# Weight transfers issued in two halves of the partitions

## The edit

Each slab is issued as two transfers, first the rows of partitions 0 to 63 and then those of 64 to 127. Both raise the slot's semaphore by 16, so a round of a slot counts 32. The waits for free slots, the order of the slabs, the ring and the layout of the weights stay. The input x, the small tables and the output are transferred as before.

```diff
         def arrived(name, i):
             at = place[name, i]
-            return slab_in[at % RING], 16 * (at // RING + 1)
+            return slab_in[at % RING], 2 * 16 * (at // RING + 1)
...
                 if at >= RING:
                     sp.wait_ge(*read_by[at - RING])
-                sp.dma_start(ring[:, at % RING, 0:width], weights[name][i]).then_inc(slab_in[at % RING], 16)
+                for half in range(2):
+                    part = slice(half * (P // 2), (half + 1) * (P // 2))
+                    sp.dma_start(ring[part, at % RING, 0:width], weights[name][i][part, :]).then_inc(slab_in[at % RING], 16)
```

## The program it belongs to

```python
mod = silu(c) @ w_ada + b_ada
shift1, scale1, gate1, shift2, scale2, gate2 = split(mod, 6)
u = rms_norm(h, g_mix) * (1 + scale1) + shift1
qa, ka, va, q_lat, kv_lat, gpre_a, gpre_b = split(u @ w_in)
y_a = sliding_window_gqa(qa, ka, va, ...) @ w_br_a
y_b = latent_attention(q_lat, kv_lat, ..., w_q_up, w_kv_up, ...) @ w_br_b
h = h + gate1 * ((sigmoid(gpre_a) * y_a + sigmoid(gpre_b) * y_b) @ w_out)
u = rms_norm(h, g_ffn) * (1 + scale2) + shift2
h = h + gate2 * ((silu(u @ w_ffn_gate) * (u @ w_ffn_up)) @ w_ffn_down)   # D_FF = 2816
```

## Where the time went without the edit

| | us |
|---|---|
| median of 3 runs | 264.11 (263.37 to 267.24) |
| profiled execution, slowest core's time | 264.34 |
| span of its slowest core (core 5) | 262.6 |
| spans of the eight cores | 259.8 to 262.6 |
| TensorE matmul busy | 198.1 (75%) |
| VectorE busy | 87.4 (33%) |
| ScalarE busy | 53.7 (20%) |
| SyncE's DMA queue | 85.20 MB in 13254 packets, 96.2% of 16 engines' span |
| HBM read | 85.16 MB, 325 GB/s over the span |
| share of DMA in the chain that ended last | 59% |

### Profiler output for the unedited kernel

One profiled execution on the slowest core, in us unless ns is written; L12 is line 12 of the kernel. 1 busy time (PEld: TensorE's weight loads), 2 busy tenths in 40 slices (PEclk: granted clock), 3 DMA queues, 4 the chain that ended last, 5 costly groups with the idle time before them and its releaser, 6 DMA issues.

```text
span 262.6 us, 2340 instructions; the slowest of 8 cores (259.8 to 262.6 us)
## 1 busy us (share of the span) xinstructions
PE 198.1 (75%) x907; PEld 77.3 (29%) x907; DVE 87.4 (33%) x190; ACT 53.7 (20%) x101; POOL 3.2 (1%) x16
## 2 busy tenths in 40 slices
PE   0799849899999899999347484895665766667665
PEld 0333414343234344565011121231111212212124
DVE  1159968530416658990341203110100020100004
ACT  1356422342652142220200004100000010100000
POOL 3000000000000000000000000000000000000000
PEclk9999997999999999999959998699999999999999
DMA  6999999999999999999999999999999999999982
GB/s 153 296 338 345 336 352 337 350 335 348 344 339 337 318 322 328 351 348 337 354 326 327 361 343 343 343 326 326 343 347 334 352 337 338 338 352 337 339 286 70
DMA packets 13535, 85.57 MB, mean 326 GB/s; under 512 B 1648, under 2 KB 2192, under 8 KB 4947
## 3 DMA queue, kind: packets, MB, share of 16 engines
q1 hardware_dynamic: 13254, 85.20, 96.2%
q10 hardware_dynamic: 270, 0.22, 0.3%
HBM read 85.16 MB, written 0.26 MB: 325 GB/s over the span
## 4 chain that ended last, share of the span: by engine, by line
DMA 59%; PE 30%; SPq 4%; DVE 3%; ACT 3%; issue 1%; ACTq 0%
PE bank L758 14%; DMA ring<-w_out 13%; DMA ring<-w_ada 12%; DMA ring<-w_ffn_up 12%; DMA ring<-w_down_end 11%; DMA ring<-w_down 11%; SPq L315 3%; PE bank L850 2%; PE bank L851 2%; PE bank L905 1%; PE bank L963 1%; PE bank L964 1%; PE bank L999 1%; DVE junk L553 1%; PE bank L827 1%
## 5 line engine op out<-in xcount | busy, mean ns | idle before, releaser
L758 PE MATMUL bank<-ring,u 128*64 128x512 f32 (+2 forms) x288 | 64.6, 569 | 19.8 <-DMA ring<-w_ffn_up 10.3
L553 DVE CUSTOM_DVE_ANT_0 junk<-ring,csilu,lane 128x1024 f32<-128x1024 f32 x32 | 41.0, 1283 | 16.6 <-DMA ring<-w_ada 16.1
L758 PEld LDWEIGHTS bank<-ring,u 128*64 128x64 f32 x288 | 23.4, 140 | 58.0 <-issue 18.9
L758 PE MATMUL bank<-ring,fT 128*64 128x512 f32 (+1 forms) x136 | 21.6, 450 | 10.0 <-DMA ring<-w_down 9.6
L735 DVE TENSOR_TENSOR sg<-sg,bank 128x512 f32<-128x512 f32 (+1 forms) x3 | 1.9, 644 | 51.9 <-ACT sg L530 51.9
L758 PE MATMUL bank<-ring,csb 128*64 128x512 f32 x64 | 15.5, 605 | 0.0
L758 PEld LDWEIGHTS bank<-ring,fT 128*64 128x64 f32 x136 | 8.0, 136 | 22.9 <-DMA ring<-w_down 11.8
L532 ACT ACTIVATE fT<-bank 128x512 f32<-128x512 f32 (+1 forms) x3 | 1.7, 563 | 63.6 <-PE bank L1057 63.6
L758 PE MATMUL bank<-ring,oAT 128*64 128x512 f32 x16 | 5.5, 823 | 7.4 <-DMA ring<-w_br 7.2
L765 PE MATMUL bank<-V,ones 1*128 1x512 f32 x4 | 3.7, 1089 | 7.9 <-DMA V<-in_rows 7.9
L395 ACT ACTIVATE u<-u,mod,gs 128x512 f32<-128x512 f32 x8 | 6.5, 814 | 14.7 <-DVE gs L560 14.7
(11 more groups left out here) (189 smaller groups left out, 191.0 us busy)
## 6 DMA issues: line engine op xcount, KB each, us to landing
ring<-w_ada SPq DMA_DIRECT2D x16, 1024.0 KB, 20.8
ring<-w_down SPq DMA_DIRECT2D x9, 1024.0 KB, 30.3
ring<-w_gate SPq DMA_DIRECT2D x8, 1024.0 KB, 26.1
ring<-w_ffn_gate SPq DMA_DIRECT2D x8, 1024.0 KB, 33.1
ring<-w_ffn_up SPq DMA_DIRECT2D x8, 1024.0 KB, 33.7
ring<-w_ga SPq DMA_DIRECT2D x4, 1024.0 KB, 17.7
ring<-w_gb SPq DMA_DIRECT2D x4, 1024.0 KB, 16.4
ring<-w_br SPq DMA_DIRECT2D x4, 1024.0 KB, 25.1
```

The lines of the kernel that those rows point to most:

```text
L553: product = nc.vector.tensor_tensor_reduce(out=junk[:], in0=w[:, n * D:(n + 1) * D], in1=csilu[:], scale=1.0, scalar=bcol[:, b_at + at + k ...
L758: last = mm(dst[half * T:(half + 1) * T, 0:n], left, w[:, half * n:(half + 1) * n], start=start, stop=stop)
```

## Expected

Weight traffic was taken to bound the kernel almost everywhere. To 264.1 us it added 1.7 us for completions, nothing for issues or the uneven end, and stated about 265.5 us, range 260 to 278 us.

## On the chip

New time over old: 1.4265, so slower.

The changed kernel takes 378.24 us (median of 4 runs, 374.77 to 381.14) against 264.11 us; the ratio is 1.4265, with a 95% interval of 1.4184 to 1.4346. The ratio is taken from the runs in which neither half of the chip's cores was in its slower state, for the changed kernel 379.40 and 374.77 us, and so is not the quotient of the two medians. The change makes the kernel 43% slower, 114 us.

What follows compares the result with a forecast made beforehand.

Steps and rivals of the forecast that it cites:

- What bounds the kernel: Almost everywhere: weight traffic, DMA engines 100% busy from 12 to 250 us; only the stream's rate, start or end matters.
- the 86 more issues are off the path: In the ramp four issues took 7.64 us while their 4 MB needs about 12 us; later slots hold the queue back.
- 86 more completions cost about 1.7 us in all: In the weight stream, extra small completion packets at an estimated 0.02 us each, 86 x 0.02 = 1.7 us.
- the number of rows stays, so what each engine must carry stays too: In the weight stream, an unchanged row count leaves each engine's load unchanged; no time was added for it.
- The strongest way to the other side: Over 240 us of stream, engines writing one half share ways: 340 to 320 GB/s, about 279 us; no separate chance.
- the 0.33 for slower: For the whole kernel, the chance given to its becoming slower by over 2%.

## Looking back

### Why the prediction was wrong

The main cause of the 114 us is the set of partitions that each transfer writes: 64 neighbouring ones, in one half of the on-chip memory, in place of all 128. The stream of weights then runs at about 228 GB/s and not at 340, from the first slab to the last, and the kernel waits for that stream. It is shown by one kernel that kept the changed kernel's number of transfers, its rows, their sizes and its reads from HBM, and only let the 64 rows of a transfer go to every second partition over all 128: it took 267.8 us, where the kernel before took 265.3 in the same session and the changed kernel takes 378.2. With that its stream ran at 336 to 345 GB/s. Whether being in one half or being neighbours is what costs was not separated.

- What bounds the kernel: right. The prediction held that the DMA engines are the limit almost throughout and that only the rate of the stream can move the end. After the change 85.2 MB at 228 GB/s give 374 us of the 378, with the DMA engines busy for 99.5% of the span.
- That the 86 more issues are off the path: right. SyncE issued four slabs of the ramp in 7.49 us, against 7.64 before. Its queue has 12% of the chain that ended last, but those are issues of up to 4 us each that are held back while the engines work off what is queued; nowhere do the engines run dry before the end.
- That 86 more completions cost about 1.7 us in all, from a guess of 0.02 us each: the size was about right. With every second partition the kernel has them all and takes 2.5 us more than the kernel before; that is one run. Its completion packets took 9 ns each, so the 1376 added ones are 0.8 us over 16 engines. The sum that was built on this term is added up wrong, 264.1 + 1.7 being 265.8 and not 265.5 us; nothing hangs on it.
- That "the number of rows stays, so what each engine must carry stays too", and with it the rate: this is the step that failed. What an engine carries stayed; how fast it delivers depends on the partitions that the transfers write. A row of 8 KB took 576 ns in the mean, not 387. The sum counted rows per engine and put at nothing where they go, which was 114 us.
- The strongest way to the other side named what was changed, the writes into one half, and as its mechanism two engines that share a way into the on-chip memory. It priced that at 340 to 320 GB/s and 279 us. The runs bear out the first, and the price was far off: 15 us, where it is 114. The mechanism fits the time of a row, whose median went from 309 to 585 ns, but it isn't shown. No number stood behind the 320, and the range ended at 278 us, below the price of this rival, which had a part in the 0.33 for slower. The condition also lasts: one core ran at 230 GB/s for 240 us before it came to 306 and then 333. The kernel before gave a price for full sharing that wasn't used: its median row took 309 ns, so by my estimate two that take turns need about 618 ns for a row each, and 16 engines of 8 KB in 618 ns are 212 GB/s, near the 228 measured.

The Trainium skill, page "SBUF — State Buffer", section "Door 1: The DMA port swizzle (why `[64,N]` ≈ `[32,N]`)", states that partitions 0 to 63 are reached through 8 of the 16 DMA ports and 64 to 127 through the other 8, with about 218 GB/s as the limit of either half. The trace comes near that figure, a little above it: 222 to 242 GB/s. By the port table of that section of the Trainium skill a transfer to partitions 32 to 95 would reach all 16; with such a transfer for half of the rows (the rest in two of 32 rows) the stream came to only 242 to 250 GB/s and the kernel to 359.0 and 372.6 us, against 269.5 for the kernel before beside it, so more than the reach of a transfer matters, perhaps which engine takes which rows. That was not resolved.

The section "Can I just issue two DMAs to hit both halves?" of that page of the Trainium skill says that two transfers to the two halves go one after the other rather than side by side. The rate in the trace agrees, 222 to 242 GB/s against 336 to 343 before, though a core can leave it, as the one that rose to 333 GB/s did. But the transfers did overlap here: the completions of the 61st slab show engines 2.3 to 3.4 us apart, where one engine spends 2.3 us on its part of a half.

What else was ruled out: the narrower reads in HBM (with reads over the whole slab and the writes of the change it still took 386.9 us, and with the change's narrow reads and every second partition it took 267.8) and the number of transfers (the same 172, split by columns over all partitions, took 279.1 us against 265.3; the 14 us over the kernel before come with its rows of 4 KB and its other way of reading HBM, not taken apart).

What stays open is why engines keep in step. Shifting eight of the engines by half a slab against the others left the rate at 224 GB/s on the slowest core, and the lag lasted to the 61st slab. Transfers that were meant to shift neighbouring engines by half a slab brought all cores to 244 to 300 GB/s between 60 and 220 us, and the cores to 301 to 353 us in one run and 304 to 376 in another, while the same with neighbours left level gave 224 to 232 GB/s and 375 to 394 us. Without any shift the rate is 227 to 236 GB/s there. That points to neighbouring engines as the ones that share, but no trace names the engine of a packet.

### What to carry to other kernels

Let every large transfer into the on-chip memory cover partitions over its whole height; if it has to be in parts, let each part take every second partition (0.9% here) and not neighbouring ones (43%); a cut by columns cost 5%. Equal bytes and rows per engine do not mean an equal rate: ask of each transfer which partitions it writes. And when a rival mechanism is a shared resource, price it at full sharing from a row of the profile first, and only then argue how often the sharers meet.

### What the runs showed of the hardware

- The slow rate can last for hundreds of microseconds: 222 to 242 GB/s in every full slice of the slowest core, while another core of the same execution rose from 230 to 333 GB/s after 240 us. The cores' spans in that execution, 340.8 to 377.6 us, lie far apart with it (303.8 to 375.4 us in another), against 259.8 to 262.6 us before.
- The DMA engines keep their distance from one another while the rate is low. With some of them held back by half a slab at the start, the completions of a slab were spread over 5.8 to 7.6 us at the second slab and 6.1 to 7.5 us at the 61st.
- 64 rows on every second partition go as fast as 128 rows: 336 GB/s from 52 to 112 us in both.
- Rows of 4 KB on all partitions cost 5.25% of the time against rows of 8 KB, with twice as many transfers; every second partition, with as many transfers and whole rows, 0.9%.
- A completion, the 4-byte packet behind an engine's rows, took 9 ns in the mean before and 17 ns in the changed kernel (same count over packet records).
